# Activations, tap table and attention weights laid out ahead by the host, in a four-stage fp32 block on one core

**Profiler page.** One profiled execution on the slowest core, in us unless ns is written; L12 is line 12 of the kernel. 1 busy time (PEld: TensorE's weight loads), 2 busy tenths in 40 slices (PEclk: granted clock), 3 DMA queues, 4 the chain that ended last, 5 costly groups with the idle time before them and its releaser, 6 DMA issues.

```text
span 1640.7 us, 24955 instructions
## 1 busy us (share of the span) xinstructions
PE 1509.3 (92%) x9966; PEld 1021.2 (62%) x9971; DVE 601.6 (37%) x1333; ACT 388.0 (24%) x813; POOL 108.7 (7%) x127
## 2 busy tenths in 40 slices
PE   6998999998896999999889999999978959999998
PEld 3554777775664777775768788878866444333333
DVE  2233322223233322222336755676564061111113
ACT  2222312222222322222223223422331011111112
POOL 2000000000000000000121122211210010000001
PEclk9999999999998999999789999999998979999999
DMA  8333444441532344441522202220120257999970
GB/s 242 103 105 114 153 154 153 153 153 56 155 97 77 129 154 153 153 153 36 169 77 79 79 3 77 78 79 31 75 103 2 103 231 321 403 420 420 420 298 26
DMA packets 149225, 245.60 MB, mean 150 GB/s; under 512 B 17082, under 2 KB 124258, under 8 KB 136850
## 3 DMA queue, kind: packets, MB, share of 16 engines
q1 hardware_dynamic: 147696, 241.75, 42.3%
q0 software_dynamic: 752, 2.29, 0.5%
q10 hardware_dynamic: 690, 0.28, 0.1%
HBM read 243.23 MB, written 1.08 MB: 149 GB/s over the span
## 4 chain that ended last, share of the span: by engine, by line
PE 86%; DVE 6%; ACT 4%; issue 2%; DMA 1%; POOL 1%; ACTq 0%; SPq 0%; DVEq 0%; POOLq 0%
PE wb L891 19%; PE acc L910 9%; PE wb L1007 7%; PE wb L1263 7%; PE wb L789 5%; PE wb L1012 4%; PE acc L867 4%; PE wb L1300 3%; PE acc L1286 3%; PE acc L1208 3%; PE acc L1108 2%; PE acc L1113 2%; PE acc L1100 2%; PE acc L1378 2%; PE wb L792 1%
## 5 line engine op out<-in xcount | busy, mean ns | idle before, releaser
L891 PE MATMUL wb<-hT,W 128*128 128x256 f32 x1408 | 308.0, 379 | 0.6 <-DVE hT L1791 0.6
L891 PEld LDWEIGHTS wb<-hT,W 128*128 128x128 f32 x1408 | 267.4, 190 | 45.1 <-issue 9.6
L910 PE MATMUL acc<-W,work 128*128 128x512 f32 x352 | 154.8, 593 | 2.1 <-DVE work L1879 2.1
L1007 PE MATMUL wb<-hT,W 128*128 128x256 f32 x512 | 122.5, 393 | 0.0
L910 PEld LDWEIGHTS acc<-W,work 128*128 128x128 f32 x352 | 66.7, 190 | 78.4 <-issue 77.4
L1263 PE MATMUL wb<-W,work 128*64 128x512 f32 x512 | 112.7, 592 | 0.0
L1007 PEld LDWEIGHTS wb<-hT,W 128*128 128x128 f32 x512 | 97.5, 196 | 14.1
L1480 ACT ACTIVATE work<-work,cols 128x256 f32<-128x256 f32 x88 | 48.0, 592 | 218.3 <-DVE work L1859 218.2
L1859 DVE TENSOR_TENSOR work<-wb,work 128x512 f32<-128x512 f32 x44 | 30.4, 692 | 166.1 <-PE wb L891 155.9
L789 PE MATMUL wb<-W,hT 128*128 128x384 f32 x256 | 89.8, 501 | 0.8 <-DMA W<-in_w_qkv_a_dram 0.8
L1263 PEld LDWEIGHTS wb<-W,work 128*64 128x64 f32 x512 | 37.1, 137 | 72.0 <-issue 71.9
(11 more groups left out here) (340 smaller groups left out, 1973.9 us busy)
## 6 DMA issues: line engine op xcount, KB each, us to landing
W<-in_experts_gate_up_dram SPq DMA_DIRECT2D x64, 1024.0 KB, 11.6
W<-in_w_up_dram SPq DMA_DIRECT2D x44, 1024.0 KB, 7.6
W<-in_w_down_dram SPq DMA_DIRECT2D x22, 1024.0 KB, 5.0
W<-in_gdn_w_in_dram SPq DMA_DIRECT2D x16, 1024.0 KB, 9.4
wide<-in_experts_down_dram SPq DMA_DIRECT2D x16, 1024.0 KB, 12.2
work<-in_experts_down_dram SPq DMA_DIRECT2D x16, 1024.0 KB, 12.5
W<-in_w_qkv_a_dram SPq DMA_DIRECT2D x24, 512.0 KB, 6.5
W<-in_gdn_w_in_dram SPq DMA_DIRECT2D x16, 512.0 KB, 5.3
```

What stands on the lines that cost most here:

```text
L891: ins = pe.matmul(wb[:, bank, half * T:(half + 1) * T], w[:, kt, f * P:(f + 1) * P], hT[:, kt, :], start=kt == 0, stop=kt == KT - 1)
L910: ins = pe.matmul(all_acc[2 * t + n], aT[:, s, f, t * P:(t + 1) * P], w_down(s)[:, f, n * 512:(n + 1) * 512], start=False, stop=False, ski ...
L1007: ins = pe.matmul(wb[:, tile // 2, tile % 2 * T:(tile % 2 + 1) * T], w[:, k, tile % 2 * P:(tile % 2 + 1) * P], hT[:, k, :], start=k == 0, ...
```

**Old kernel.**

- median of 3 runs: 1641.55 us
- profiled execution, its own time: 1642.48 us
- its span: 1640.7 us
- mean granted clock of TensorE: 0.967
- TensorE busy (products): 1509.3 us, 92%
- VectorE busy: 601.6 us, 37%
- ScalarE busy: 388.0 us, 24%
- DMA, mean over the span: 150 GB/s
- TensorE on the chain that ended last: 86%

**Reference program.**

```python
h = rmsnorm(x, attn_norm[0])                      # x: 1 x 256 x 1024
q, k, v = split(h @ w_qkv_a[0], 3)                # 16 heads of 64
x = x + attention(rope(q), rope(k), v) @ w_o_a[0]
x = x + conv_ffn(rmsnorm(x, ffn_norm[0]), w_up[0], conv_w[0], conv_b[0], w_down[0])
k, v = split(rmsnorm(x, kv_norm) @ w_kv_b, 2)     # 4 key heads, shared by 16 query heads
q = rope(rmsnorm(x, attn_norm[1]) @ w_q_b[0])
x = x + window_attention(q, rope(k), v, sinks_b) @ w_o_b[0]
x = x + conv_ffn(rmsnorm(x, ffn_norm[1]), w_up[1], conv_w[1], conv_b[1], w_down[1])
x = rmsnorm(x, final_norm)
...                                               # gated delta rule, experts, projection
```

**Modification.** The host supplies x transposed, the columns of gains and taps as one table, and the projection weights of each attention step as one block that is contiguous in each partition. hT is loaded and scaled in place for the first norm. The transposes of the rows and of x for the first norm are gone, and with them the eleven loads and the wait for them. Rows of x, the early constants and the rest of the table are loaded behind the first weights.

```diff
@@ sync
-            early = where["le"][0]
-            sp.dma_start(cst[:, 0:early], consts[:, 0:early]).then_inc(s_const, 16)
-            sp.dma_start(xres[:], a["x"].rearrange("a (t p) n -> p (a t) n", p=P)).then_inc(s_x, 16)
-
+            sp.dma_start(cols[:, 0, :], a["columns"][:, 0, :]).then_inc(s_cols, 16)
+            sp.dma_start(hT[:], a["x_columns"]).then_inc(s_xT, 16)
+
+            def first_rows():
+                early = where["le"][0]
+                sp.dma_start(cst[:, 0:early], consts[:, 0:early]).then_inc(s_const, 16)
+                sp.dma_start(xres[:], a["x"].rearrange("a (t p) n -> p (a t) n", p=P)).then_inc(s_x, 16)
+                sp.dma_start(cols[:, 1:7, :], a["columns"][:, 1:7, :]).then_inc(s_cols, 16)
+
+            sp.sem_inc(s_trn, 4)
...
+                loads, part = (3, 1024) if l == 0 else (4, 896)
...
-                    dst = w_heads(l, s)
-                    src = w.rearrange("(k p) c -> p k c", p=P)
-                    if l == 0:
-                        for part in range(3):
-                            sp.dma_start(dst[:, :, part * P:(part + 1) * P],
-                                         src[:, :, bass.ds(i * P + part * D, P)])\
-                                .then_inc(g.front_in[s], 16)
-                    else:
-                        kv = a["w_kv_b"].rearrange("(k p) c -> p k c", p=P)
-                        sp.dma_start(dst[:, :, 0:256], src[:, :, bass.ds(i * 256, 256)])\
+                    for n in range(loads):
+                        sp.dma_start(W[:, s, n * part:(n + 1) * part],
+                                     w[bass.ds(i, 1), :, n * part:(n + 1) * part].rearrange("i p n -> p (i n)"))\
                             .then_inc(g.front_in[s], 16)
-                        for c in range(2):
-                            sp.dma_start(dst[:, :, 256 + c * HD:256 + (c + 1) * HD],
-                                         kv[:, :, bass.ds(i * HD, HD)]).then_inc(g.front_in[s], 16)
-                        sp.dma_start(dst[:, :, 384:448], kv[:, :, bass.ds(i * HD + 256, HD)])\
-                            .then_inc(g.front_in[s], 16)
+                    if l == 0 and isinstance(i, int) and i == 0:
+                        first_rows()
...
-            sp.wait_ge(s_rows, 16 * ROW_LOADS)
@@ tensor
-            pe.wait_ge(s_const, 16)
-            pe.wait_ge(s_rows, ROW_LOADS * 16)
-            for n, r in enumerate(ROW_TILES):
-                ins = pe.transpose(wb[:, n // 4, (n % 4) * 128:(n % 4) * 128 + r], rows[0:r, n, :],
-                                   ident[0:r, 0:r])
-            ins.then_inc(s_cols, 1)
...
-            transpose_norm(0)
             heads(0, 0)
@@ scalar
-            for n, r, src in loads:
-                act.dma_start(rows[r:r + src.shape[0], n, :], src).then_inc(s_rows, 16)
...
+                if c == 0:
+                    act.wait_ge(s_cols, NORM_COLS_IN)
+                    act.wait_ge(s_xT, 16)
+                    for b in (1, 3):
+                        for k in (2 * b, 2 * b + 1):
+                            ins = act.activation(hT[:, k, :], hT[:, k, :], ACT.Copy, scale=cols[:, 0, k:k + 1])
+                        ins.then_inc(s_hTa, 1)
+                    return
...
+                if c == 0:
+                    evac_norm(0, gains)
+                    act.wait_ge(s_sin, ANGLES_READY)
+                    act.activation(sin16[:, :, 8:16], ang[:, 0], ACT.Sin).then_inc(s_sin, 1)
+                    act.activation(cos16[:, :, 0:8], ang[:, 0], ACT.Sin, scale=0.5).then_inc(s_sin, 1)
@@ vector
+            dve.wait_ge(s_cols, NORM_COLS_IN)
+            dve.wait_ge(s_xT, 16)
+            for k in (0, 4):
+                dve.tensor_tensor(hT[:, k:k + 2, :], hT[:, k:k + 2, :], bcast(cols[:, 0, k:k + 2], 2, T), ALU.mult)\
+                    .then_inc(s_hT, 1)
...
-            dve.wait_ge(s_cols, COLS_TRANSPOSED)
-            link(dve.memset(cols[:, 0:1, 40:96], 0.0))
-            for n, r in enumerate(ROW_TILES):
-                ins = dve.tensor_copy(cols[:, n, 0:r], wb[:, n // 4, (n % 4) * P:(n % 4) * P + r])
-            ins.then_inc(s_cols, 1)
```

More of the change, by code:

```diff
@@ L216, in build @@
         work = Arena("work", 12416)
-        rows = work.take(7, P)[0:96]
         AW = 448
@@ L341, in bcast @@
             return x.to_broadcast(shape)
-        s_const, s_x, s_rows, s_vec, s_pos = (sem(n) for n in ("const", "x_in", "rows_in", "vec_in", "pos_in"))
+        s_const, s_x, s_xT, s_vec, s_pos = (sem(n) for n in ("const", "x_in", "xT_in", "vec_in", "pos_in"))
         s_zero = sem("zeros_set")
         dve_chain, act_chain, pool_chain = sem("dve_chain"), sem("act_chain"), sem("pool_chain")
-        s_cols, COLS_TRANSPOSED, COLS_READY = sem("cols_steps"), 1, 2
+        s_cols, NORM_COLS_IN, COLS_IN = sem("cols_in"), 16, 32
         s_sin, ANGLES_READY, SINES_READY = sem("sines_steps"), 1, 3
@@ L548, in heads @@
                 g = att[l]
-                w = a["w_qkv_a"][0] if l == 0 else a["w_q_b"][0]
+                w = a["att0_heads"] if l == 0 else a["att1_heads"]
                 wo = a["w_o_a"][0] if l == 0 else a["w_o_b"][0]
                 hw = 128 if l == 0 else 256
+                loads, part = (3, 1024) if l == 0 else (4, 896)
                 def front(i, s):
-                    dst = w_heads(l, s)
-                    src = w.rearrange("(k p) c -> p k c", p=P)
-                    if l == 0:
-                        for part in range(3):
-                            sp.dma_start(dst[:, :, part * P:(part + 1) * P],
-                                         src[:, :, bass.ds(i * P + part * D, P)])\
-                                .then_inc(g.front_in[s], 16)
-                    else:
-                        kv = a["w_kv_b"].rearrange("(k p) c -> p k c", p=P)
-                        sp.dma_start(dst[:, :, 0:256], src[:, :, bass.ds(i * 256, 256)])\
-                            .then_inc(g.front_in[s], 16)
-                        for c in range(2):
-                            sp.dma_start(dst[:, :, 256 + c * HD:256 + (c + 1) * HD],
-                                         kv[:, :, bass.ds(i * HD, HD)]).then_inc(g.front_in[s], 16)
-                        sp.dma_start(dst[:, :, 384:448], kv[:, :, bass.ds(i * HD + 256, HD)])\
-                            .then_inc(g.front_in[s], 16)
+                    for n in range(loads):
+                        sp.dma_start(W[:, s, n * part:(n + 1) * part],
+                                     w[bass.ds(i, 1), :, n * part:(n + 1) * part].rearrange("i p n -> p (i n)"))\
+                            .then_inc(g.front_in[s], 16)
+                    if l == 0 and isinstance(i, int) and i == 0:
+                        first_rows()
                 def back(i, s):
@@ L720, in _ @@
         def _(pe):
-            pe.wait_ge(s_const, 16)
-            pe.wait_ge(s_rows, ROW_LOADS * 16)
-            for n, r in enumerate(ROW_TILES):
-                ins = pe.transpose(wb[:, n // 4, (n % 4) * 128:(n % 4) * 128 + r], rows[0:r, n, :],
-                                   ident[0:r, 0:r])
-            ins.then_inc(s_cols, 1)
             def transpose_norm(c):
-                if c == 0:
-                    pe.wait_ge(s_cols, COLS_READY)
-                    pe.wait_ge(s_x, 16)
                 for t in range(TT):
-                    if c:
-                        pe.wait_ge(s_xres, 2 * (c - 1) + t + 1)
+                    pe.wait_ge(s_xres, 2 * (c - 1) + t + 1)
                     for b in range(4):
@@ L1385, in _ @@
         def _(act):
[L1387 to L1396, removed]
-            for n, r, src in loads:
-                act.dma_start(rows[r:r + src.shape[0], n, :], src).then_inc(s_rows, 16)
             link = Chain(act, act_chain)
-            act.wait_ge(s_sin, ANGLES_READY)
-            act.activation(sin16[:, :, 8:16], ang[:, 0], ACT.Sin).then_inc(s_sin, 1)
-            act.activation(cos16[:, :, 0:8], ang[:, 0], ACT.Sin, scale=0.5).then_inc(s_sin, 1)
             def square(c, t):
@@ L1417, in evac_norm @@
             def evac_norm(c, gains):
-                act.wait_ge(s_cols, COLS_READY)
+                if c == 0:
[6 more added lines that the diff above has]
+                    return
+                act.wait_ge(s_cols, COLS_IN)
                 for dst, base in gains:
@@ L1428, in norm @@
             def norm(c, gains):
-                act.wait_ge(s_const, 16)
+                if c == 0:
[3 more added lines that the diff above has]
+                    act.activation(cos16[:, :, 0:8], ang[:, 0], ACT.Sin, scale=0.5).then_inc(s_sin, 1)
                 act.activation(root_of_eps[:], const("eps"), ACT.Sqrt)
                 square(c, 0)
-                evac_norm(c, gains)
+                if c:
+                    evac_norm(c, gains)
                 square(c, 1)
@@ L1786, in evac_norm @@
             def evac_norm(c, gains):
-                dve.wait_ge(s_cols, COLS_READY)
+                dve.wait_ge(s_cols, COLS_IN)
                 for b in (0, 2):
```

(23 more changed lines are left out.)

**Predicted.** The prediction took the kernel's start as bound by loads, not by the transposes. It summed 7.6 (start) - 0.8 (clock) + 2.1 (second attention) = 8.9 us gained, so 1632.6 us, range 1629.5 to 1636.0.

**Effect.** About level: a run takes 0.43% less time than it did.

The changed kernel takes 1633.23 us, median of 5 runs, against 1640.46 us for 5 runs of the kernel before: 7.2 us less, a ratio of 0.9957 with a 95% interval of 0.9946 to 0.9968. The profiled execution took 1633.76 us, with a span of 1631.9 us. Busy time of TensorE went from 1509.3 to 1503.5 us; the bytes moved rose from 245.60 to 246.73 MB, in 113,128 packets instead of 149,225.

What follows compares the result with a forecast made beforehand.

Steps and rivals of the forecast that it cites:

- The start: Start of the kernel: transposed x and one step's weights land sooner, first product at about 10.8 us, 7.6 us gained.
- What counts is that the first weights no longer wait: Start of the kernel: transposes run in the load's shadow, their removal alone worth nothing; earlier first weights bring the 7.6 us.
- I expect no new wait: First attention: rows of x and second step's weights, needed only after 32 products (12.65 us), cause no new wait.
- The clock: First products: without transposes ahead, more of them may run slow (395 ns each against 335 later); 0.8 us taken off.
- The second attention: Its beginning: key and value weights in long pieces land at 412.1 us or earlier, giving about 2.1 us.

**Why the prediction was right, and which of its steps were wrong.**

The change gained 7.2 us of 1640.46 (1633.23 us, ratio 0.9957, interval 0.9946 to 0.9968). The forecast was 8.9 us less and 1632.6 us. The main cause is the start of the program: the first product no longer waits for the eleven row loads, for the transposes behind them, or for weights issued only after those loads. The first attention weights landed at 11.11 us in place of 18.34, and the first copy of its products came 6.26 us earlier. With everything else changed but the first weights held back until the other early loads were in, the kernel gained nothing (1639.94 us, ratio 1.0000, interval 0.9991 to 1.0009). That the absolute time came within 0.6 us is partly luck: the forecast started from 1641.55 us, the median of 3 runs, and took off 1.7 us more than was gained against the 1640.46 us of 5 runs.

**The start, forecast 7.6 us, measured 7.24 us.** The forecast took transposed x and one step's weights, 2.62 MB, at 2.0 us plus 350 GB/s from the first issue, which gives 11.2 us, and shaded it to 10.8 for a faster rate; the first product came at 11.15. The DMA engines moved 409 GB/s from 6 to 11 us, but 370 over 3 to 11 us. Scaling of transposed x ended at 10.3 us, ahead of the weights, as forecast.

**"What counts is that the first weights no longer wait", with the transposes in the shadow of that load: wrong.** Before, two chains ended within a microsecond: the weights at 18.34 us, and the rows with the transposes behind them at 17.6 us. The timeline of the kernel before shows both:

```profile
13.92 3.67 PE L739 MATMUL wb<-cst,xres 128*128 128x128 f32 x16 [1.40 <-DVE cols L1763]
18.39 12.64 PE L789 MATMUL wb<-W,hT 128*128 128x384 f32 x32 [0.79 <-DMA W<-in_w_qkv_a_dram]
```

Removing the transposes is indeed worth next to nothing by itself: with them gone but the weights held back the first product started at 18.07 us. But the same is true of the weights' wait, which the forecast credited with 7.6 us. Deleting only that wait brought the weights in by 14.8 us and still left the first product at 18.75 us, behind the transposes, with nothing gained (ratio 1.0018, interval 1.0008 to 1.0027). Keeping the transposes with early weights in the new layout made the kernel slower (1.0013, interval 1.0004 to 1.0022), since the row loads then landed at 15.59 us in place of 10.86. The two parts had to go together, and the forecast of 7.6 us came out because the change removed both. The row that says "TensorE waited 0.79 us for the DMA" says how much removing that wait alone can bring.

**The layout of the first attention's weights was given no share: a gap in the prediction.** With transposed x and the new order kept, but these weights in their old pieces of 512 bytes, the kernel took 1640.11 us, ratio 1.0004 (0.9995 to 1.0013). The first product came 1.4 us later, and the second step's weights landed at 32.7 us, which held TensorE for 3.3 us. With full DMA engines the short pieces moved 301 GB/s where the long ones moved 409, and SyncE's queue spent 9.8 us on issuing the second step's three loads, against 1.4 us. With only steps 2 to 7 in old pieces the full gain stayed (0.9948, interval 0.9934 to 0.9961). So the layout pays where TensorE waits for the load, and nowhere else. The page "DMA: Bandwidth & Descriptors" of the Trainium skill puts the least size for full rate at 512 bytes (section Specifications); here 512 bytes gave about three quarters of the rate of 4 KB pieces, and the measurement decides.

**"I expect no new wait": held, but only just.** In the changed kernel the second step's products start at 29.2 us. In two profiled executions in which the first step finished sooner (copies at 23.6 and 23.4 us against 24.80), the second step's weights landed at 28.0 and 27.9 us, just as TensorE was ready for them; neither lost more than about 0.1 us. A first step faster than these would have to wait, so a faster one would bring little over a microsecond at most (29.2 against 27.9 us). The scale factor of each token was ready at 19.1 us, well ahead of the copy.

**The clock, forecast a loss of 0.8 us, measured 0.97 us.** The first 32 products took 13.62 us against 12.65. The timeline of weight loads into TensorE shows the slow part, first in the changed kernel, last in the kernel before:

```profile
13.24 0.33 PEld L772 LDWEIGHTS wb<-W,hT 128*128 128x128 f32 x1 [0.31 <-issue]
13.88 0.33 PEld L772 LDWEIGHTS wb<-W,hT 128*128 128x128 f32 x1 [0.31 <-issue]
...
17.08 7.06 PEld L772 LDWEIGHTS wb<-W,hT 128*128 128x128 f32 x22 [0.31 <-issue]
...
22.39 8.02 PEld L789 LDWEIGHTS wb<-W,hT 128*128 128x128 f32 x25 [0.31 <-issue]
```

One product every 0.64 us until 17.08 us, then one every 0.33: half the pace, as at the lower of the two levels (1.2 of 2.4 GHz), although the granted clock of the stretch reads 1.00. The slow part began with the first product after an idle TensorE and lasted 5.9 us; before, with transposes ahead and then 0.79 us of idling, 4.0 us. This term is not firm, and its agreement with the forecast is luck: in two executions with the same start as the changed kernel the same instructions took 12.28 and 12.54 us, and in the first of these the 16 products of the next step then took 7.05 us in place of 5.36.

**The second attention, forecast 2.1 us, measured 2.24 us.** From the first issue to the first copy it was 23.59 us before and 21.35 after. With only these weights back in the old pieces it was 23.90 us, and the kernel took 5.1 us less than before in place of 7.2 (0.9977, interval 0.9968 to 0.9986). The forecast gave the load all of its 2.1 us; of the 2.24, 1.6 us is the load (7.30 us from issue to product in place of 8.89) and the rest the pace of the first products, which the forecast did not count. Of that rest no run gives a firm size: with the new layout the first 16 products took 5.4 to 5.5 us in three executions and 6.6 in two, and the whole stretch 21.2 to 21.4 us in those three but 22.9 and 23.4 in those two. So the agreement of the whole is partly luck.

**What the sum left out.** The profile's spans differ by 8.8 us, the forecast by 8.9, and the medians by 7.2 with an interval of about 5 to 9 us. In the profile 0.5 us is given back at the end of the first attention, where the last output products took 5.27 us against 4.78 at a lower granted clock (0.73 in that stretch against 0.78); with steps 2 to 7 in old pieces the same products took 4.67 us, and what sets this stays open. The 0.8 us that seems gained after the second attention's first copy (1211.4 us to the end of the span against 1212.2), where no instruction was changed, is no gain: the old kernel with only the wait deleted took 1211.1 us there. The profiled execution of the kernel before was a slower one (1642.48 us against a median of 1640.46), so the 7.2 us of the medians is the better size of the gain.

**What to carry to other kernels.**

Where two chains meet at the first product, read when each of them would have been ready before crediting the removal of one; the one that is said to have released it may have ended less than a microsecond after the other. At the start of a program with full DMA engines the time is bytes over rate, up to the second step's weights too: put first what the first product needs, and give those loads long contiguous runs. Loads that are hidden behind TensorE gain nothing from a new layout. Small loads on another queue are delayed when large efficient ones are let in beside them.

**What the runs showed of the hardware.**

- With busy DMA engines, weights in pieces of 512 bytes moved at 301 GB/s and in pieces of 4 KB at 409 GB/s, over the same 5 us of two otherwise equal starts (both stretches also hold the end of the load of transposed x). The queue of SyncE also stalled: three loads of 512 KB took 9.84 us to issue in short pieces and 1.42 us in long ones.
- Eleven row loads of 0.28 MB on ScalarE's queue ended at 10.86 us alone beside x and constants, at 12.03 us beside weights in short pieces, and at 15.59 us beside weights in long pieces, though the long pieces moved more bytes per second. The page "DMA: Bandwidth & Descriptors" of the Trainium skill (section Queues, rings and completion order) says that a DMA engine takes its queues in turn and switches only after a whole packet. By that rule a queue of small packets loses to one whose packets carry more bytes, and the three landing times agree with it. No run separates this from another difference: behind long pieces SyncE had issued both steps' weights by 6.3 us, behind short ones only by 15.7 us, so more was queued beside the rows.
- TensorE's slow stretch after idling differed between executions of the same instructions: the first 32 products took between 12.28 and 13.62 us. With transposes directly ahead they took 10.63 and 11.30 us, but then the next 16 ran slow (6.19 and 6.78 us against 5.36).
